# Three groups of four modulation vectors: column sums on TensorE in quarters of the array, then copied and turned

## The chip, the cores and the metric

The kernel runs on one core of a Trainium2 chip. The metric is the device time of one execution in microseconds (us), lower is better. The engines are TensorE (PE), VectorE (DVE), ScalarE (ACT), GpSimd (POOL) and SyncE (SP), which issues the weight transfers.

## What is computed

One call runs three transformer layers over 256 tokens of 1024 features, batch 1: a sparse-attention mixer (here "nsa"), a dilated-attention mixer ("dil"), and a block of feed-forward, hybrid mixer (convolution and a gated delta rule) and feed-forward. Before each sublayer the tokens are normalised and then modulated by vectors that depend on one conditioning row `c`:

```python
mod = silu(c) @ w_ada + b_ada            # 1024 -> 3 * 1024 (or 9 * 1024)
shift, scale, gate = split(mod, 3)
h = rms_norm(x, g) * (1.0 + scale) + shift
x = x + gate * mixer(h)
```

Shifts, scales and gates are halves of 512 columns here; each half is a "vector" with a number n from 0 to 29, n % 6 below 4 being a shift or a scale, 4 and 5 a gate. All is float32.

## The kernel before

**Weights.** SP streams all weights in units of 128 x 1024 numbers through a ring of six slots. A unit of a projection is split by ACT into a rounded part (`w_hi`, L572) and by DVE into the remainder (`w_lo`, L577). PE runs a projection (`gemm_steps`, L599) in four such units for 1024 inputs; per unit and token tile (there are two) there are four products with the rounded weights (L618, L620: high and low part of the activations) and two with the remainder (L633), so 48 products of 512 columns for one output of 512 columns. The remainder products wait for DVE's L577.

**Vectors.** A vector's weights come through the same ring, and DVE multiplies and adds them up in eight steps (`ada_step`, L760 and L766) into one of four accumulators `ada_acc` of 128 x 512; `acc_slot` (L125) says which: n % 4, but 2 for vector 5. What is left is the sum over the 128 partitions. `ada_sum` (L786) does it on PE: for a shift or scale, four products with a column of ones (L797), each with 128 columns of the accumulator as the stationary operand and one moving column, which puts the 512 sums on 128 partitions x 4 columns of bank 7; for a gate, one product of 512 columns (L800) into bank 6. `ada_collect` (L824) on DVE then adds the bias and writes `mod_shift` or `mod_scale` (L842, L847, L848). Vectors 6 to 9, 12 to 15 and 24 to 27 (`TOGETHER`, L46) are collected together: the collect waits until all four are summed. Before the first step of a vector, `ada_step` waits on `ada_summed` until the vector that had the same accumulator before is summed (L748 to L750); vector 5 has that of vector 6.

**Where the three groups are summed.** Vectors 6 to 9 and 12 to 15 in `by_halves` (L1681), which PE runs for the first half of the output projections `nsa_out` and `dil_out`: 16 steps, the turns (128x128 transposes, L709) of the second half of the attention output, and then

```python
            for n in vectors:
                for _ in range(8):
                    next(steps)
                ada_sum(pe, n)
            for _ in steps:
                pass
```

so the fourth sum stands behind all 48 steps. Vectors 24 to 27 are summed in `mix_pe` (L2474 to L2484) in the first half of `b_out`, the first of them right behind the turns at step 24 and then six steps between two.

**DVE around them.** The engine runs its queue in order. In `nsa_dve` (L1545 to L1551): the gate of the second half, remainders, the split of the turned second half (`turned_left_dve`, L1124), remainders up to the second unit of the next output (`stream_ahead`, L1548), eight steps of vector 5, the collect of vectors 6 to 9; then `residual_half_dve` (L910, the gated sum L918), two remainders, the collect of gate 5 (L853), the second half's gated sum (L944), and the norm: squares on ACT (L957), a power on POOL (L990), a scale row on DVE (L1006 or L1008), turns with it on PE (L1020), shift on ACT (L1032), split on DVE (L1041, L1043). In `dil_dve` (L1906 to L1910) it is the same without a vector, in `mix_dve` (L2265 to L2280) the collect up to 28 stands behind the merge of `b_out` (L2275). POOL adds the gated sums to `x` (L927), starting from DVE's L918.

**PE around them.** `into_norm` (L1087) runs the second half of the output projection tile by tile, with the sum of vector 5 eight steps in for the first layer, and the turns of the norm between its steps. `fill` (L1082) issues products that nothing reads.

Of the kernel before, what the change touches and what calls it, by code (L numbers as in the profile page):

```python
# [43 lines left out]
SUMS = 4  # L44
FFN_ADAS = {"ffn1": {j: 15 + j for j in range(1, 9)}, "ffn2": {1: 28, 2: 29}}
TOGETHER = {n: range(a, a + 4) for a in (6, 12, 24) for n in range(a, a + 4)}  # L46
COLLECTED_BEFORE = {7: 6, 8: 6, 9: 6, 11: 10, 12: 10, 13: 10, 25: 24, 26: 24, 27: 24, **{n: n - 1 for n in range(17, 24)}, 29: 28}
TURN_IN_UNIT = 12
TURN_BEHIND = (16, 10, 4)
# [70 lines left out]
def ready_count(n):  # L120

    return ADA_ORDER.index(n) + 1


def acc_slot(n):  # L125

    return 2 if n == 5 else n % SUMS
# [276 lines left out]
def build(nc, A, const_ap, out, last_block=2):  # L404
    ctx = ExitStack()
    with ctx:
# [3 lines left out]
        def sem(name):  # L410
            return ctx.enter_context(nc.semaphore(name))
# [88 lines left out]
        c_ready = sem("c_ready")  # L500
        bias_cleared = sem("bias_cleared")
        ada_summed = sem("ada_summed")
        mod_ready = sem("mod_ready")
        dve_chain = sem("dve_chain")
        x_half, x_full = sem("x_half"), sem("x_full")
# [274 lines left out]

        def sum_columns(n):
            if n in TOGETHER:
                return bank[7][:, 4 * (n % 6):4 * (n % 6) + 4]
            return bank[n] if n < SUMS else bank[7]

        def ada_sum(pe, n):  # L786

            _, units = plan.outputs["ada", n]
            pe.wait_ge(ada_units, plan.units[units[-1]][2] + 1)
            if n >= SUMS:  # L790
                first = TOGETHER[n][0] if n in TOGETHER else n
                pe.wait_ge(mod_ready, ready_count(4) if n == 5 else ready_count(first) - 1)
            acc = ada_acc[:, acc_slot(n), :]
            sums = sum_columns(n)
            if n % 6 < 4:
                for c in range(4):
                    mm = pe.matmul(sums[:, c:c + 1], acc[:, c * P:(c + 1) * P], ones[:, 0:1],  # L797
                                   start=True, stop=True)
            else:
                mm = pe.matmul(bank[6][:, :], ones, acc, start=True, stop=True)  # L800
            mm.then_inc(ada_summed, 1)

        def ada_direct(pe, n, first, last):

# [342 lines left out]
        def turned_left_dve(dve, name, banks, pair=None):  # L1147

            for b in banks:
                await_turn(dve, name, b)  # L1150
                left_rest(dve, name, b, turn_bank(name, b), pair or lhs_pair)
# [241 lines left out]
        def nsa_dve(dve, link):  # L1393
# [151 lines left out]
            gated(1)  # L1545
            stream_to("dve", out_units[2])
            turned_left_dve(dve, "nsa_o", range(2, 4))
            stream_ahead("dve", "nsa_out", 0)  # L1548
            for kk in range(KC):
                ada_beside(5, kk)  # L1550
# [130 lines left out]
        def by_halves(pe, stage, name, ready, src, products, vectors):  # L1681
# [10 lines left out]
                next(steps)  # L1692
            pe.wait_ge(o_ready, ready + 2)
            turn_tokens(pe, name, src, range(2, 4))
            for n in vectors:
                for _ in range(8):
                    next(steps)
                ada_sum(pe, n)
            for _ in steps:
                pass  # L1700

# [138 lines left out]
        def dil_dve(dve, link):  # L1840
# [65 lines left out]
            gated(1)  # L1906
            stream_to("dve", out_units[2])
            turned_left_dve(dve, "dil_o", range(2, 4))
            stream_ahead("dve", "dil_out", 0)
            ada_collect_up_to(16)  # L1910

# [235 lines left out]
        def mix_dve(dve, link):  # L2147
# [117 lines left out]
            b_units, m_units = plan.outputs["b_out", 0][1], plan.outputs["mix_out", 0][1]  # L2265
            stream_to("dve", b_units[2])
            gained_left_dve(dve, "y_b", (2, 3), dn_gain)
            dve.wait_ge(d["y"], 2 * DN_HEADS)
            for j in range(2):
                for tt in range(TT):  # L2270
# [121 lines left out]
        def mix_pe(pe):  # L2392
# [83 lines left out]
                next(steps)  # L2476
            pe.wait_ge(d["y"], 2 * DN_HEADS)
            turn_tokens(pe, "y_b", lambda tt, c: y_b[:, tt, c, :], (2, 3))
            for n in range(24, 28):
                ada_sum(pe, n)  # L2480
                for _ in range(6):
                    next(steps)
            for _ in steps:
                pass  # L2484
            steps = gemm_steps(pe, "b_out", 1, from_lhs, "y_b", 512)
# [624 lines left out]
```

## Time and profile before

| | |
|---|---|
| median of 3 runs | 1175.96 us (1175.91 to 1179.25) |
| the profiled execution | 1179.17 us |
| its span, from first to last instruction | 1177.4 us |
| mean granted clock of TensorE | 0.987 |
| PE busy | 1102.1 us (94%) |
| DVE busy | 855.3 us (73%) |
| ACT busy | 549.7 us (47%) |
| POOL busy | 149.6 us (13%) |

All times in the rows are from the start of the span. A float32 product of the program shows as two matmul records (`x8` for the four products of one sum), a turn as one. In a timeline the columns are start, duration, engine, line, operation, output <- inputs, shapes and count; in brackets at the end the idle time of the engine before it and what ended it. A record's end is modelled and overlaps the next record, so what a group of products costs is read from starts: from its own start to that of a later product.

### The profile page before, as it was taken

How to read it: one execution, taken by the hardware profiler on the slowest of the kernel's cores; microseconds unless marked ns; L12 is line 12 of the kernel's file. 1: busy time of each engine (PE TensorE's matmuls, PEld its weight loads, DVE VectorE, ACT ScalarE, POOL GpSimd, SP SyncE). 2: the span in 40 equal slices, each digit the busy share in tenths (PEclk: the TensorE clock that was granted, in tenths of full speed). 3: DMA queues.
4: the chain of work that ended last, by engine and by line, in shares of the span. 5: the costliest groups of instructions: out<-in, count | busy, mean ns of one | idle time of the engine just before them, and what ended most of it. 6: DMA issues, size and time to landing. Idle time of an engine off the chain costs nothing.

```text
span 1177.4 us, 19654 instructions
## 1 busy us (share of the span) xinstructions
PE 1102.1 (94%) x7522; PEld 926.6 (79%) x7522; DVE 855.3 (73%) x1432; ACT 549.7 (47%) x989; POOL 149.6 (13%) x108
## 2 busy tenths in 40 slices
PE   5798899999999999999999999898988999999997
PEld 5676588787677788878778887888888877888886
DVE  5867788798895899965499847757585566865554
ACT  1253565534655534444477655542241435444442
POOL 0010131131412000001000002006050120000020
PEclk9999899999999999999999999998989999999999
DMA  8875445478654699965464644931011345955561
GB/s 319 292 269 199 133 127 192 149 260 289 220 181 143 205 345 346 343 216 182 128 220 148 196 162 134 314 107 57 20 37 39 108 152 169 340 174 185 187 181 61
DMA packets 143390, 221.57 MB, mean 188 GB/s; under 512 B 10851, under 2 KB 66616, under 8 KB 143170
## 3 DMA queue, kind: packets, MB, share of 16 engines
q1 hardware_dynamic: 140532, 216.39, 55.6%
q10 hardware_dynamic: 2765, 3.93, 1.0%
q8 instruction: 60, 0.98, 0.3%
q14 instruction: 33, 0.26, 0.1%
HBM read 219.24 MB, written 1.05 MB: 187 GB/s over the span
## 4 chain that ended last, share of the span: by engine, by line
PE 59%; DVE 4%; issue 2%; ACT 2%; POOL 1%; DMA 1%; POOLq 0%; ACTq 0%; DVEq 0%
PE bank L618 16%; PE bank L633 15%; PE bank L620 15%; PE bank L2569 5%; PE bank L709 2%; PE bank L2682 1%; PE bank L1020 1%; PE bank L2586 1%; DMA ring<-in_w_in 1%; DVE w_parts L577 1%; PE bank L797 0%; PE bank L800 0%; ACT left_tmp L1032 0%; DVE ada_acc L766 0%; ACT w_parts L572 0%
## 5 line engine op out<-in xcount | busy, mean ns | idle before, releaser
L572 ACT CAST w_parts<-ring 128x1024 fp32r<-128x1024 f32 (+2 forms) x288 | 290.0, 1036 | 237.3 <-DMA ring<-in_w_ffn_up 71.0
L577 DVE TENSOR_TENSOR w_parts<-ring,w_parts 128x1024 fp32r<-128x1024 f32 (+2 forms) x276 | 338.7, 1265 | 82.4 <-ACT w_parts L572 75.8
L618 PE MATMUL bank<-w_parts,lhs_hi 128*128 128x512 f32 (+2 forms) x960 | 382.6, 399 | 11.5 <-issue 5.4
L620 PE MATMUL bank<-w_parts,lhs_lo 128*128 128x512 f32 (+2 forms) x960 | 373.5, 389 | 0.0
L633 PE MATMUL bank<-w_parts,lhs_hi 128*128 128x512 f32 (+2 forms) x960 | 262.4, 392 | 6.5 <-DVE w_parts L577 6.5
L618 PEld LDWEIGHTS bank<-w_parts,lhs_hi 128*128 128x128 f32 x960 | 181.7, 189 | 50.2 <-issue 9.8
L633 PEld LDWEIGHTS bank<-w_parts,lhs_hi 128*128 128x128 f32 x960 | 179.3, 189 | 44.7 <-DVE w_parts L577 10.2
L620 PEld LDWEIGHTS bank<-w_parts,lhs_lo 128*128 128x128 f32 x960 | 181.9, 190 | 31.6 <-issue 1.0
L766 DVE SCALAR_TENSOR_TENSOR ada_acc<-ring,c_act,ada_acc 128x512 f32<-128x512 f32 x203 | 166.9, 822 | 15.1 <-DMA ring<-in_ada_w 3.6
L618 PE MATMUL bank<-w_parts,up_hi 128*128 128x512 f32 x176 | 68.7, 391 | 0.0
L620 PE MATMUL bank<-w_parts,up_lo 128*128 128x512 f32 x176 | 68.5, 389 | 0.0
L927 POOL TENSOR_TENSOR x<-x,xn 128x512 f32<-128x512 f32 x10 | 17.6, 1780 | 390.3 <-DVE xn L918 390.3
L709 PEld LDWEIGHTS bank<-const,arena 128*128 128x128 f32 (+2 forms) x318 | 37.4, 141 | 17.0 <-issue 5.4
L709 PE MATMUL bank<-const,arena 128*128 128x128 f32 (+2 forms) x318 | 45.2, 274 | 5.7 <-issue 1.3
L633 PE MATMUL bank<-w_parts,up_hi 128*128 128x512 f32 x176 | 48.5, 390 | 0.0
L2132 DVE SCALAR_TENSOR_TENSOR arena<-arena,cols 128x256 f32<-128x256 f32 x96 | 42.2, 481 | 1.9 <-ACT arena L2122 0.5
L2011 DVE TENSOR_TENSOR arena<-arena,bank 128x256 f32<-128x256 f32 x44 | 17.4, 418 | 34.7 <-ACT arena L2023 34.4
L2023 ACT ACTIVATE arena<-bank 128x256 f32<-128x256 f32 x44 | 15.8, 380 | 53.6 <-PE bank L633 52.9
L2569 PE MATMUL bank<-arena 64*64 64x64 f32 x960 | 33.9, 223 | 6.5 <-issue 6.5
L577 POOL TENSOR_TENSOR w_parts<-ring,w_parts 128x1024 fp32r<-128x1024 f32 x12 | 30.7, 2560 | 66.3 <-ACT w_parts L572 66.3
L618 PEld LDWEIGHTS bank<-w_parts,up_hi 128*128 128x128 f32 x176 | 33.0, 188 | 6.8
L620 PEld LDWEIGHTS bank<-w_parts,up_lo 128*128 128x128 f32 x176 | 33.1, 188 | 6.8
(360 smaller groups left out, 1366.2 us busy)
## 6 DMA issues: line engine op xcount, KB each, us to landing
ring<-in_w_ffn_up SPq DMA_DIRECT2D x176, 256.0 KB, 4.2
ring<-in_w_ada SPq DMA_DIRECT2D x72, 512.0 KB, 5.3
ring<-in_ada_w SPq DMA_DIRECT2D x48, 512.0 KB, 4.8
ring<-in_w_ffn_down SPq DMA_DIRECT2D x44, 512.0 KB, 4.5
ring<-in_w_in SPq DMA_DIRECT2D x44, 512.0 KB, 4.6
ring<-in_dil_w_in SPq DMA_DIRECT2D x32, 512.0 KB, 4.4
ring<-in_nsa_w_in SPq DMA_DIRECT2D x20, 512.0 KB, 4.8
ring<-in_w_in SPq DMA_DIRECT2D x20, 416.0 KB, 4.4
```

What stands on the lines that cost most here:

```text
L572: eng.copy(hi, raw).then_inc(hi_ready, 1)
L577: eng.tensor_tensor(lo, raw, hi.bitcast(F32), ALU.subtract).then_inc(lo_ready[who], 1)
L618: pe.matmul(b, x_hi, w, start=(k0 + k == 0), stop=False)
L620: mm = pe.matmul(b, x_lo, w, start=False, stop=False)
L633: mm = pe.matmul(bank[2 * plan.pair[o] + tt][:, 0:n], x_hi, lo[:, k * n:(k + 1) * n], start=False, stop=last_k)
L709: mm = pe.transpose(bank_of_turn(i)[0:mout, col:col + kin], src, ident[0:kin, 0:kin])
L766: ins = dve.scalar_tensor_tensor(acc, w, s, acc, ALU.mult, ALU.add)
L927: pool.tensor_tensor(x[:, tt, A_HALF], x[:, tt, A_HALF], y_gated[:, tt, :], ALU.add).then_inc(x_half, 1)
L2011: dve.tensor_tensor(up_h[:, j % 2, tt, :], up_a[:, j % 2, tt, :], gemm_bank(name + "_up", j, tt)[:, 256:512], ALU.mult).then_inc(bank_free ...
L2023: act.activation(up_a[:, j % 2, tt, :], gemm_bank(name + "_up", j, tt)[:, 0:256], ACT.Silu).then_inc(silu_done, 1)
L2132: ins = dve.scalar_tensor_tensor(a, p[:, h, tap:tap + T], tap_weight(b, tap, h), a, ALU.mult, ALU.add)
L2569: mm = pe.matmul(out[half, m * HALF:(m + 1) * HALF], left[half, m, :], right(half, m), start=True, stop=True)
```

## The change

The four vectors of a group are summed at once by `four_sums`: four products with 32 columns of ones as the stationary operand and a whole accumulator of 512 columns as the moving one, each into its own quarter (32 partitions) of bank 6. DVE copies the bank into the accumulator of the group's last vector (`four_rows`), and PE turns the copy in four blocks into bank 7 (`four_turned`), each turn counting one `ada_summed`. The collect reads the same sums from other columns of bank 7. `four_sums` stands right behind the turns, waits for the DVE steps of all four vectors and, as before, for the earlier collects; `four_turned` stands 20 steps later (behind step 36 in `by_halves`, behind step 44 in `b_out`). DVE's copy stands behind the split of the turned second half, ahead of the remainders that follow.

```diff
+TOGETHER_AT = {6: 0, 12: 1, 24: 2}
...
         def sum_columns(n):
             if n in TOGETHER:
-                return bank[7][:, 4 * (n % 6):4 * (n % 6) + 4]
+                return bank[7].rearrange("p (c q) -> p q c", q=P)[:, 32 * acc_slot(n), :]
...
+        def four_sums(pe, first):
+            for n in range(first, first + 4):
+                pe.wait_ge(ada_units, plan.units[plan.outputs["ada", n][1][-1]][2] + 1)
+            pe.wait_ge(mod_ready, ready_count(first) - 1)
+            for j in range(4):
+                mm = pe.matmul(bank[6][32 * j:32 * j + 32, :], ones[:, 0:32], ada_acc[:, j, :], start=True, stop=True)
+            mm.then_inc(four_summed, 1)
+        def four_rows(dve, first):
+            dve.wait_ge(four_summed, TOGETHER_AT[first] + 1)
+            dve.tensor_copy(ada_acc[:, acc_slot(first + 3), :], bank[6][:, :]).then_inc(four_copied, 1)
+        def four_turned(pe, first):
+            pe.wait_ge(four_copied, TOGETHER_AT[first] + 1)
+            for c in range(4):
+                pe.transpose(bank[7][:, c * P:(c + 1) * P], ada_acc[:, acc_slot(first + 3), c * P:(c + 1) * P],
+                             ident).then_inc(ada_summed, 1)
...
             turned_left_dve(dve, "nsa_o", range(2, 4))
+            four_rows(dve, 6)
             stream_ahead("dve", "nsa_out", 0)
...
-            for n in vectors:
-                for _ in range(8):
-                    next(steps)
-                ada_sum(pe, n)
+            four_sums(pe, vectors[0])
+            for _ in range(20):
+                next(steps)
+            four_turned(pe, vectors[0])
             for _ in steps:
                 pass
...
             turned_left_dve(dve, "dil_o", range(2, 4))
+            four_rows(dve, 12)
             stream_ahead("dve", "dil_out", 0)
...
             gained_left_dve(dve, "y_b", (2, 3), dn_gain)
+            four_rows(dve, 24)
             dve.wait_ge(d["y"], 2 * DN_HEADS)
...
-            for n in range(24, 28):
-                ada_sum(pe, n)
-                for _ in range(6):
-                    next(steps)
+            four_sums(pe, 24)
+            for _ in range(20):
+                next(steps)
+            four_turned(pe, 24)
             for _ in steps:
                 pass
```

## Rows read from the trace of the kernel before

**Rows 1.** Chain of waits that ended last, shares of the span by engine.
```profile
PE 59%; DVE 4%; issue 2%; ACT 2%; POOL 1%; DMA 1%; POOLq 0%; ACTq 0%; DVEq 0%
```
**Rows 2.** The same chain in order of time (start, us, what), four projection steps.
```profile
942.33 0.91 PE bank L633 x4
```
**Rows 3.** Timeline of PE, nsa_out.
```profile
195.53 0.95 PE L797 MATMUL bank<-const,ada_acc 128*128 128x1 f32 x8
...
196.66 0.40 PE L620 MATMUL bank<-w_parts,lhs_lo 128*128 128x512 f32 x1
...
211.79 0.73 PE L633 MATMUL bank<-w_parts,lhs_hi 128*128 128x512 f32 x2 [0.57 <-DVE w_parts L577]
```
**Rows 4.** Busy time by windows, nsa_out: us, DVE busy (records), PEclk, DMA, GB/s.
```profile
195.50:212.30 16.80, 16.05 (x22) 1.00 0.84 282
```
**Rows 5.** Timeline of DVE, nsa_out.
```profile
195.51 3.50 DVE L577 TENSOR_TENSOR w_parts<-ring,w_parts 128x1024 fp32r<-128x1024 f32 x3
198.93 0.75 DVE L758 SCALAR_TENSOR_TENSOR ada_acc<-ring,c_act,rows 128x512 f32<-128x512 f32 x1
...
207.58 4.16 DVE L577 TENSOR_TENSOR w_parts<-ring,w_parts 128x1024 fp32r<-128x1024 f32 x2
...
212.55 0.69 DVE L944 TENSOR_TENSOR xn<-bank,gate_row 128x512 f32<-128x512 f32 x1 [0.22 <-PE bank L633]
```
**Rows 6.** Timeline of PE, dil_out.
```profile
352.21 0.48 PE L618 MATMUL bank<-w_parts,lhs_hi 128*128 128x512 f32 x1
...
363.16 0.48 PE L618 MATMUL bank<-w_parts,lhs_hi 128*128 128x512 f32 x1
...
369.87 0.73 PE L633 MATMUL bank<-w_parts,lhs_hi 128*128 128x512 f32 x2 [0.56 <-DVE w_parts L577]
```
**Rows 7.** Timeline of DVE, dil_out.
```profile
363.34 0.23 DVE L842 TENSOR_TENSOR mod_shift<-bank,cols 128x4 f32<-128x4 f32 x2 [5.74 <-PE bank L797]
...
364.44 1.29 DVE L918 TENSOR_TENSOR xn<-bank,gate_row 128x512 f32<-128x512 f32 x2
365.65 4.17 DVE L577 TENSOR_TENSOR w_parts<-ring,w_parts 128x1024 fp32r<-128x1024 f32 x2
370.64 0.69 DVE L944 TENSOR_TENSOR xn<-bank,gate_row 128x512 f32<-128x512 f32 x1 [0.82 <-PE bank L633]
```
**Rows 8.** Timeline of PE, b_out.
```profile
932.05 0.47 PE L618 MATMUL bank<-w_parts,lhs_hi 128*128 128x512 f32 x1 [0.52 <-ACT lhs_hi L1130]
...
940.34 0.40 PE L618 MATMUL bank<-w_parts,lhs_hi 128*128 128x512 f32 x1
```
**Rows 9.** Timeline of DVE, b_out.
```profile
940.15 1.29 DVE L2275 TENSOR_TENSOR arena<-arena,bank 128x512 f32<-128x512 f32 x2 [3.96 <-PE bank L633]
```
**Rows 10.** Timeline of PE, four products in quarters of the array (L2426).
```profile
708.60 0.39 PE L620 MATMUL bank<-w_parts,lhs_lo 128*128 128x512 f32 x1
708.92 0.64 PE L2426 MATMUL bank<-arena,one_column 128*32 128x256 f32 x8
...
709.83 0.40 PE L620 MATMUL bank<-w_parts,lhs_lo 128*128 128x512 f32 x1
```
**Rows 11.** Timeline of PE, one float32 product of 512 columns (L800) between steps.
```profile
206.51 1.02 PE L800 MATMUL bank<-ada_acc,const 128*128 128x512 f32 x2
...
207.60 0.39 PE L620 MATMUL bank<-w_parts,lhs_lo 128*128 128x512 f32 x1
```
**Rows 12.** Timeline of PE, one group of four turns between steps.
```profile
273.49 0.60 PE L709 MATMUL bank<-const,arena 128*128 128x128 f32 x4
...
274.15 0.40 PE L620 MATMUL bank<-w_parts,lhs_lo 128*128 128x512 f32 x1
```
**Rows 13.** Groups by line and shape: copies of 128x512 from PSUM on DVE.
```profile
L722 DVE COPY arena<-bank 128x512 f32<-128x512 f32 x5 | 3.4, 688 | 2.8 <-PE bank L709 2.8
```
**Rows 14.** Busy time by windows, two stretches: us, PE busy (records), PEclk, DMA, GB/s.
```profile
750.00:755.00 5.00, 2.70 (x14) 1.00 0.97 337
795.00:810.00 15.00, 11.98 (x292) 0.77 0.24 72
```

More of the change, by code:

```diff
@@ L502, in build @@
         ada_summed = sem("ada_summed")
+        four_summed, four_copied = sem("four_summed"), sem("four_copied")
         mod_ready = sem("mod_ready")
```

## The prediction, made before the changed kernel ran

> **What bounds the kernel now.** I read the chain of waits first. It belongs to TensorE (PE) for 59% and to VectorE (DVE) for 4% of the span [rows 1]; it breaks off in the norm behind dil_out, so for nsa_out and dil_out I followed the waits by hand in the timelines of both engines. In a stretch without waits one step of a projection (a 512-column product) costs 0.91 / 4 = 0.228 us [rows 2]. I call that a step; an output of 1024 inputs has 48 of them. The change touches three places that have the same code on PE and very different neighbours.
>
> In nsa_out a sum (eight records, four float32 products of one column) starts at 195.53, and the second step behind it starts at 196.66, so it takes 1.13 - 0.23 = 0.90 us of PE [rows 3]. But PE isn't what ends this stage: at 211.79 it waits for the DVE's remainder of the last weight unit [rows 3], and DVE has no gap that counts, 16.05 us busy of 16.8 [rows 4], from the remainders at 195.51 over the eight steps of vector 5 from 198.93 to the two slow remainders of 207.58 (2.08 us each, GpSimd adds beside them); the gated sum at 212.55 waits 0.22 for PE, which had just waited for DVE [rows 5]. **Here DVE bounds.**
>
> In dil_out it's the other way round. From the first step behind the turns (352.21) to the first step of the next output (363.16) lie 10.95 us, of which 32 steps are 7.3 and the four sums 3.65, 0.91 each [rows 6]. DVE sits idle for 5.74 us until the fourth sum, and only then runs the collects, the gated sum at 364.44 and the remainders of 365.65 to 369.82 [rows 7], for which PE waits 0.56 at 369.87 [rows 6], and a wait of the same length stands at the weight unit before. **Here the last sum bounds DVE, and DVE then bounds PE.**
>
> In b_out PE bounds alone. The first step behind the first sum starts at 932.05, held for 0.52 by the left operand from ScalarE (and the DVE remainder behind it), and the next output starts at 940.34: 8.29 us, of which 24 steps are 5.46 and 0.09 a restart, so 2.74 for three sums [rows 8]. DVE idles 3.96 before 940.15 and waits for PE [rows 9]. PE's granted clock is 1.00, the 2.4 GHz level, in nsa_out [rows 4].
>
> **What goes.** Per group sixteen products, 32 records: 4 x 0.90 = 3.6 us of PE. The last of the four sums in nsa_out and dil_out stood behind step 48; the new turns stand behind step 36, 12 steps earlier.
>
> **What comes, on PE.** Four quarter products of 512 columns. No such product of 512 columns is in the trace; the nearest are four of 256 columns in quarters: from the step at 708.60 to the second step behind them at 709.83 are 1.23 us, less two steps 0.78 [rows 10]. A single 512-column float32 product on the whole array costs 207.60 - 206.51 - 0.23 = 0.86 [rows 11], so 256 columns more are 0.43. Bounds: 0.78 (the width is free) and 4 x 0.86 = 3.4 (the quarters run one after another). Eight records of quarters start within 0.57 us, less than the 0.86 that two such products would need in series, so they run side by side; I take 0.78 + 0.43 = 1.2. Then four turns of 128x128, which stand in the trace as one group: 274.15 - 273.49 - 0.23 = 0.43 [rows 12]. Together 1.63 instead of 3.65: **2.0 us of PE saved per group.**
>
> **What comes, on DVE.** A copy of 128x512 from PSUM, 0.688 us [rows 13], with the gap to its neighbour 0.72; up to 1.2 where GpSimd works beside it, by the ratio 2.08 to 1.17 of the remainders [rows 5]. It never waits for the quarters: they start right behind the turns whose results DVE is still splitting when they are done.
> The Trainium skill, page "TensorEngine Tiling (Array Packing)", section Performance Considerations, speaks against the change here: tiling makes TensorE faster but not the emptying of PSUM, and after a fourfold gain the copy may become the bottleneck. By that rule the sum would be three copies on the path, about +2.2 us, instead of the sum below. The trace agrees in nsa_out, where DVE is full, and not in the other two, where DVE idles.
>
> **What moves, place by place.**
> nsa_out: the copy sits behind the last left split and ahead of the remainder of 195.51. Everything that DVE does up to 211.74 moves by 0.72. A second wait hides here: the accumulator of vector 5 is that of vector 6, and the first step of 5 waits until 6 is counted as summed. Before, that was at step 24; now it is counted with the first turn, behind step 36. PE: the steps behind the turns begin 8 steps before 195.53, at 193.65; +1.2 quarters, +20 steps gives 199.4, and the first turn is out at about 199.7. DVE wants the step at 198.93 + 0.72 = 199.65 [rows 5]. A tie; I count 0.75 in all, bounds 0.72 and, with quarters in series, 3. PE comes to the next output 2.0 us earlier and spends it: first it waits for vector 5's sum (whose DVE steps end later now), then for both remainders. What was 211.79 becomes 212.54, and the gated sum, ScalarE's squares, GpSimd's power and the norm's turns follow in single file. **+0.75.**
>
> dil_out: DVE copies in its gap and nothing is behind it that PE needs soon. The turns end at 352.2 + 1.2 + 20 steps + 0.43 = 358.4, five us before the old fourth sum. The collects (1.1 us) are over before the output is ready; the output ends 2.05 earlier, at 361.1, its first tile 0.25 before that, so the gated sum starts at 360.9 instead of 364.44. The last remainder ends 5.38 us behind that start, as in 364.44 to 369.82: 366.3. PE comes to it at 361.1 + 20 steps and restarts = 366.4. Both waits of 0.56 are gone, and 369.87 becomes 366.4. The gated sum of the next half, which waited for PE at 370.64 [rows 7], and GpSimd's adds, which start from the first gated sum, move as much. **-3.4**; bounds -2.05 (the waits stay) and -3.5 (GpSimd's own shift).
>
> b_out: the quarters start where the first sum stood and end 1.2 later, at about 931.6, before the left operand that PE waits for anyway: they are hidden as the first sum was; without that cover they would cost 0.3 more than it. Left on the path are 0.43 for the turns against 2.74. **-2.3**; bounds -1.5 and -2.4. DVE's copy moves the remainders of 0.72 into its idle 3.96.
>
> **Sum:** +0.75 - 3.4 - 2.3 = -4.95 us. The profiled execution, 1179.17 us with a span of 1177.4, would be 1174.2 with a span of 1172.4. It lies 3.2 over the median of the three runs, 1175.96, and at their upper end (1175.91 to 1179.25); from the median the sum gives **1171.0**.
>
> **Rivals.**
> 1. *The quarters run one after another* (the change doesn't do what it says): 2.25 us more per group. The first turn in nsa_out comes out at 201.9, DVE waits 2.2 ahead of vector 5's first step, place +2.95; dil_out keeps -1.2, b_out -0.3. Sum +1.4: **1177.4**, slower. It decides once the quarters take over 1.3 us. Against it stand the quarters of [rows 10]. 6%.
> 2. *The copy ends every wait.* Were DVE full in all three places, PE's savings would become waits and each copy would count: +2.2, **1178.2**, with copies of 1.2 even 1179.6. For it nsa_out, against it the gaps of [rows 7, 9]. 6%. The rule of the Trainium skill named above is this case.
> 3. *The clock.* In nsa_out PE would idle some 3.3 us in the eight before 212.5: the 0.57 of before, the 2.0 saved and the 0.75 of delay. After a stretch of this kind at 795 the granted clock went to the 1.2 GHz level, 0.77 in the mean of 15 us, or 3.45 us lost; but with 2.70 of 5 us busy at 750 it stayed at 1.00 [rows 14], and nsa_out would keep about as much. Price up to 3.45: **1174.4**. 8%.
> 4. *In dil_out only PE's own saving arrives*, as something else holds the remainders: -2.05 for -3.4, **1172.4**. 10%.
> 5. *The runs' own two levels*: the median falls on the upper one, **1174.2**. 10%.
>
> **The numbers.** 60% for the forecast. Some 0.3% (3.5 us) is what a measurement of this kernel can tell from no change. Faster by more than that: the forecast and a fifth of case 4, 62%. Within it: cases 3, 5, the rest of 4 and half of 1 and 2, 31%. Slower: the upper ends of 1 and 2 and what I overlook, 7%. The range goes from 1169.0 (all bounds at their best) to 1174.8, over cases 3 to 5; 1 and 2 stay outside.
>
> **What would show it.** Eight quarter records within about 1.0 us; no one-column products of vectors 6 to 9, 12 to 15, 24 to 27; in nsa_out PE's wait for the last remainder grown from 0.57 to several tenths more or split over two waits, ending 0.75 later; DVE's first step of vector 5 at most 0.2 late; in dil_out DVE's idle time ended by PE's output and no longer by a sum, and PE's two waits gone; in b_out about 6.0 us from the first step to the next output (5.46 + 0.09 + 0.43). If nsa_out loses more than 1.5 us, or dil_out gains under 2, the sum is wrong.

## The result and the profile after

The changed kernel takes **1165.8 us** (median of 4 runs, 1164.13 to 1166.04) where the kernel before, run beside it, takes 1177.61 (1175.91 to 1180.15): a ratio of **0.9896** (95% interval 0.9869 to 0.9923), so 11.8 us faster. The forecast was 1171.0 with a range of 1169.0 to 1174.8. The profiled execution took 1165.85 us with a span of 1164.0.

The chain that ended last is of little use for a comparison this time. In the changed kernel it can be followed back over a smaller part of the span than in [rows 1]:

```profile
PE 24%; DVE 2%; issue 1%; ACT 1%; POOL 0%; POOLq 0%; ACTq 0%; DVEq 0%
```

So I compared stages instead: the start of the same PE product at both ends of a stage, in both traces, and the difference of the two lengths.

| stage | forecast, us | first trace after less first trace before, us |
|---|---|---|
| start to 150 | 0 | +0.4 |
| nsa_out | +0.75 | **+0.9** |
| dilated attention, 300 to 324 | 0 | **-2.0** |
| dil_out | -3.4 | **-3.4** |
| weight-bound stretch, 728 to 783 | 0 | -0.9 |
| delta rule, 783 to 910 | 0 | **-6.0** |
| b_out | -2.3 | **-2.3** |
| all else | 0 | within 0.2 in all |
| span | -4.95 | -13.4 |

The three places moved nearly as forecast. Nearly 9 us came from stages that the change does not touch. Not all of that is the change's: a second trace of the kernel before (before_again, below) differs from the first, with the same code, by -1.6 up to 150, by -2.0 from 300 to 324, by +1.5 from 375 to 450 and by +1.9 from 728 to 783, but by only 0.1 in the delta rule.

**nsa_out.** First three rows of the kernel before that neither [rows 3] nor the prediction shows: the turns, the second step behind them, and a wait of PE ahead of the one of 0.57.

```profile
192.82 1.03 PE L709 MATMUL bank<-const,arena 128*128 128x128 f32 x8
...
193.93 0.40 PE L620 MATMUL bank<-w_parts,lhs_lo 128*128 128x512 f32 x1
...
209.56 0.72 PE L633 MATMUL bank<-w_parts,lhs_hi 128*128 128x512 f32 x2 [0.19 <-DVE w_parts L577]
```

Timeline of PE after the change (answers to rows 3; columns as there). From the start of the turns to the second step behind them there are now 2.30 us (193.25 to 195.55) instead of 1.11, so the quarters cost 1.19, counted as in [rows 10]; 0.99 of that lie behind their own start, and most of the rest is that they start later behind the turns than a step did. The new turns cost 200.59 - 199.93 - 0.23 = 0.43. PE then waits three times, 1.65, 1.16 and 0.56, where it waited twice, 0.19 and 0.57:

```profile
193.25 1.03 PE L711 MATMUL bank<-const,arena 128*128 128x128 f32 x8
194.22 1.06 PE L811 MATMUL bank<-ada_acc,const 128*32 128x512 f32 x8
195.21 0.50 PE L620 MATMUL bank<-w_parts,lhs_hi 128*128 128x512 f32 x1
195.55 0.40 PE L622 MATMUL bank<-w_parts,lhs_lo 128*128 128x512 f32 x1
...
199.93 0.60 PE L823 MATMUL bank<-const,ada_acc 128*128 128x128 f32 x4
...
200.59 0.40 PE L622 MATMUL bank<-w_parts,lhs_lo 128*128 128x512 f32 x1
...
206.76 1.13 PE L802 MATMUL bank<-ada_acc,const 128*128 128x512 f32 x2 [1.65 <-DVE ada_acc L768]
...
210.88 0.73 PE L635 MATMUL bank<-w_parts,lhs_hi 128*128 128x512 f32 x2 [1.16 <-DVE w_parts L579]
...
213.11 0.73 PE L635 MATMUL bank<-w_parts,lhs_hi 128*128 128x512 f32 x2 [0.56 <-DVE w_parts L579]
```

Timeline of DVE there (answers to rows 5). The turns ahead of the place start 0.43 later than before (193.25 against 192.82). Counted from them, the remainders behind the copy start 0.44 later (196.38 against 195.51), vector 5 starts 0.87 later (200.23 against 198.93), and the gated sum 0.90 later (213.88 against 212.55). Vector 5 waits 0.37 for the first turn, so the turns decide when it starts; by these rows a shorter copy would only have made DVE wait longer for them (no run tried it):

```profile
195.78 0.68 DVE L817 COPY ada_acc<-bank 128x512 f32<-128x512 f32 x1
196.38 3.48 DVE L579 TENSOR_TENSOR w_parts<-ring,w_parts 128x1024 fp32r<-128x1024 f32 x3
200.23 0.75 DVE L760 SCALAR_TENSOR_TENSOR ada_acc<-ring,c_act,rows 128x512 f32<-128x512 f32 x1 [0.37 <-PE bank L823]
...
208.89 4.16 DVE L579 TENSOR_TENSOR w_parts<-ring,w_parts 128x1024 fp32r<-128x1024 f32 x2
...
213.88 0.69 DVE L967 TENSOR_TENSOR xn<-bank,gate_row 128x512 f32<-128x512 f32 x1 [0.22 <-PE bank L635]
```

**dil_out.** In the kernel before the turns start at 351.42 (not shown in [rows 6]):

```profile
351.42 1.03 PE L709 MATMUL bank<-const,arena 128*128 128x128 f32 x8
```

PE (answers to rows 6): from the start of the turns to the next output there are 9.88 us (350.63 to 360.51) instead of 11.74 (351.42 to 363.16), so PE saves 1.86. The product that waited 0.56 at 369.87 starts at 365.69, and no wait of that size is left: it stands 0.42 behind the step ahead of it, 0.19 more than a step. From the turns that is 15.06 us instead of 18.45, so 3.39 less:

```profile
350.63 1.04 PE L711 MATMUL bank<-const,arena 128*128 128x128 f32 x8
351.60 1.06 PE L811 MATMUL bank<-ada_acc,const 128*32 128x512 f32 x8
...
360.51 0.39 PE L620 MATMUL bank<-w_parts,lhs_hi 128*128 128x512 f32 x1
...
365.27 0.39 PE L622 MATMUL bank<-w_parts,lhs_lo 128*128 128x512 f32 x1
365.69 0.73 PE L635 MATMUL bank<-w_parts,lhs_hi 128*128 128x512 f32 x2
```

DVE (answers to rows 7): the collect starts at 357.94 instead of 363.34. What ends DVE's wait ahead of the gated sum at 360.26 is PE's output (L635) and no sum any more, and the next half's gated sum starts at 366.46 instead of 370.64:

```profile
357.94 0.23 DVE L865 TENSOR_TENSOR mod_shift<-bank,cols 128x4 f32<-128x4 f32 x2 [0.70 <-PE bank L823]
...
360.26 1.29 DVE L941 TENSOR_TENSOR xn<-bank,gate_row 128x512 f32<-128x512 f32 x2 [1.17 <-PE bank L635]
361.46 4.17 DVE L579 TENSOR_TENSOR w_parts<-ring,w_parts 128x1024 fp32r<-128x1024 f32 x2
366.46 0.69 DVE L967 TENSOR_TENSOR xn<-bank,gate_row 128x512 f32<-128x512 f32 x1 [0.82 <-PE bank L635]
```

**b_out.** PE (answers to rows 8): 6.00 us from the first step to the next output instead of 8.29. The turns stand at 925.64:

```profile
921.02 0.47 PE L620 MATMUL bank<-w_parts,lhs_hi 128*128 128x512 f32 x1 [0.31 <-issue]
...
925.64 0.60 PE L823 MATMUL bank<-const,ada_acc 128*128 128x128 f32 x4
...
927.02 0.39 PE L620 MATMUL bank<-w_parts,lhs_hi 128*128 128x512 f32 x1
```

DVE (answers to rows 9) idles 1.24 instead of 3.96 ahead of the merge, and still waits for PE:

```profile
926.81 1.28 DVE L2301 TENSOR_TENSOR arena<-arena,bank 128x512 f32<-128x512 f32 x2 [1.24 <-PE bank L635]
```

**The delta rule**, which the forecast left out. Its length runs from the product that waits 1.07 for DVE to the first turn behind it. Timeline of PE in the kernel before (not shown ahead of the prediction): 137.39 us from the first row to the last. The row in the middle is what to see: a product of L2569 starts after 1.63 us of idle time that ends with "issue", that is, with nothing that the profile shows. Three more such stalls stand at 835.18 (1.75), 891.21 (1.53) and 904.26 (1.64).

```profile
782.80 0.45 PE L2586 MATMUL bank<-arena,const 128*128 128x256 f32 x1 [1.07 <-DVE arena L2263]
...
821.95 0.51 PE L2569 MATMUL bank<-arena 64*64 64x64 f32 x10 [1.63 <-issue]
...
920.19 0.66 PE L709 MATMUL bank<-const,arena 128*128 128x128 f32 x4 [0.35 <-DVE arena L2789]
```

The same of the changed kernel: 131.41 us. The largest such stall is 0.74; one more, of 0.39, is over 0.25.

```profile
777.79 0.67 PE L2612 MATMUL bank<-arena,const 128*128 128x256 f32 x2 [1.07 <-DVE arena L2288]
...
815.70 0.51 PE L2595 MATMUL bank<-arena 64*64 64x64 f32 x10 [0.74 <-issue]
...
909.20 0.55 PE L711 MATMUL bank<-const,arena 128*128 128x128 f32 x3 [0.35 <-DVE arena L2815]
```

### The profile page after: what moved, and what is told of

It reads as the page before. It is cut to its first block and busy times, and to the rows that moved or that the text cites. A ratio compares the mean times of both kernels' runs of the same rounds, so it can differ in the third digit from the quotient of the medians.

```text
span 1164.0 us, 19531 instructions
## 1 busy us (share of the span) xinstructions
PE 1095.0 (94%) x7462; PEld 917.3 (79%) x7462; DVE 855.5 (73%) x1435; ACT 549.7 (47%) x989; POOL 149.7 (13%) x108
## 5 line engine op out<-in xcount | busy, mean ns | idle before, releaser
L635 PE MATMUL bank<-w_parts,lhs_hi 128*128 128x512 f32 (+2 forms) x960 | 259.9, 389 | 5.5 <-DVE w_parts L579 5.5
L635 PEld LDWEIGHTS bank<-w_parts,lhs_hi 128*128 128x128 f32 x960 | 178.0, 188 | 42.5 <-DVE w_parts L579 8.8
L635 PE MATMUL bank<-w_parts,up_hi 128*128 128x512 f32 x176 | 48.4, 390 | 0.0
L620 PEld LDWEIGHTS bank<-w_parts,up_hi 128*128 128x128 f32 x176 | 33.0, 188 | 6.8
L635 PEld LDWEIGHTS bank<-w_parts,up_hi 128*128 128x128 f32 x176 | 33.0, 188 | 6.8
```

The source lines that it names most:

```text
L620: pe.matmul(b, x_hi, w, start=(k0 + k == 0), stop=False)
L635: mm = pe.matmul(bank[2 * plan.pair[o] + tt][:, 0:n], x_hi, lo[:, k * n:(k + 1) * n], start=False, stop=last_k)
```

## The experiments

The DMA view of a stretch lists the queue "instruction". In the delta rule of the kernel before it moved 19 packets, 0.31 MB, so 16 KB each. The Trainium skill, page "Advanced Engine Details and Errata", section ISA Cache, says that a sequencer holds its instructions in pieces of 16 KB, which are 256 instructions; the packets' size agrees. The change shortens PE's stream: the page of the profile counts x7462 matmuls and as many weight loads instead of x7522, and there are six waits fewer, so 42 instructions go per group (20 matmuls, 20 weight loads, 2 waits), and 84 ahead of the delta rule. Hence **theory A**: the place of the delta rule in these pieces decides how often PE runs dry there.

All runs in one table. "Waits" are PE instructions on semaphores that were reached long before, put in the first feed-forward's up projection; they do nothing but move the stream, and their number is counted in the traces. "Delta" is the length defined above; "issue" is the idle time that ended with nothing visible, of the 1920 products of the delta rule's main line (L2569 before, L2595 after) on lane_mem and arena, from the view of groups by line.

| run | edit | median beside before, us | ratio (interval) | delta, us | issue, us |
|---|---|---|---|---|---|
| before | | | | 137.4 | 6.7 |
| before_again | none | 1177.44 / 1178.76 | 0.9981 (0.9964 to 0.9998) | 137.4 | 8.0 |
| before_third | none | 1177.08 / 1179.83, one run each | | 137.0 | 7.6 |
| p256_before | before + 257 waits | 1179.49 / 1178.76 | 1.0 (0.9982 to 1.0019) | 139.1 | 6.3 |
| only6 | nsa_out's group alone + 42 | 1180.06 / 1179.37 | 1.0006 (0.9983 to 1.0029) | 139.4 | 6.7 |
| only12 | dil_out's group alone + 42 | 1173.64 / 1179.37 | 0.9955 (0.9935 to 0.9976) | 137.0 | 6.9 |
| pad_after | changed + 84 | 1172.57 / 1179.37 | 0.9941 (0.9916 to 0.9966) | 136.5 | 7.4 |
| only24 | b_out's group alone | 1174.89 / 1178.76 | 0.997 (0.995 to 0.9991) | 132.4 | 3.1 |
| only24_again | the same | 1174.36 / 1179.83, one run each | | 133.2 | 2.8 |
| p64_before | before + 64 | 1167.8 / 1179.83, one run each | | 129.3 | 0.0 |
| p128_before | before + 128 | 1170.74 / 1179.83, one run each | | 130.5 | 0.5 |
| pad_before | before + 172 | 1172.64 / 1179.37 | 0.9948 (0.9926 to 0.997) | 132.3 | 1.9 |
| no6_plain | nsa_out old, rest new | 1169.11 / 1177.82 | 0.9928 (0.9902 to 0.9954) | 133.3 | 1.7 |
| after | | 1165.8 / 1177.61 | 0.9896 (0.9869 to 0.9923) | 131.4 | 1.1 |
| after_again | the changed kernel | 1165.81 / 1177.82 | 0.9902 (0.9876 to 0.9928) | 130.9 | 1.1 |
| p256_after | changed + 257 | 1169.38 / 1177.82 | 0.9928 (0.9903 to 0.9954) | 132.8 | 0.4 |
| no6 | nsa_out old, rest new, + 214 | 1165.52 / 1177.82 | 0.99 (0.987 to 0.993) | 131.9 | 1.4 |
| lean | before, short weight transfers | 1172.03 / 1176.02 | 0.996 (0.9941 to 0.9979) | 131.7 | 0.5 |
| no6_p106 | nsa_out old, rest new, + 106 | 1165.37 / 1176.02 | 0.9909 (0.9887 to 0.9931) | 129.6 | 0.0 |
| p149_after | changed + 149 | 1164.13 / 1176.02 | 0.9908 (0.9884 to 0.9931) | 129.5 | 0.0 |

before_again is the kernel before itself, and its interval leaves out 1: medians of this kernel that differ by 0.2% tell nothing.

**Does the place in the stream matter?** The edit of the waits, as all runs with waits have it (the list's length sets the number):

```diff
-                    gemm(pe, name + "_up", j, from_lhs, norm, 512)
+                    for _ in gemm_steps(pe, name + "_up", j, from_lhs, norm, 512):
+                        if name == "ffn1" and j >= 2 and pads:
+                            pads.pop()
+                            pe.wait_ge(c_in, 48)
+                            pe.wait_ge(first_const_in, 16)
+                            pe.wait_ge(x_in, 16)
```

pad_after gives the changed kernel the old place back, pad_before gives the kernel before the new one (172 more is 84 fewer by a whole piece of 256).

> The changed kernel, with 84 instructions on PE more that only wait for semaphores long set, spread over steps of ffn1_up outputs 2 and on, so that every PE instruction of the delta rule stands at the same place of PE's instruction stream as in the kernel before. Theory A (where the instruction blocks of 16 KB begin decides the gaps that no engine releases): the gaps of 1.5 to 1.75 us at four places of the delta rule come back, +3.8 us against the changed kernel, about 1169.6, and up to 1171.5 if the clock falls again at the start of the delta rule. Theory B (the times at which the stages come decide, or the change itself): the pads are hidden beside the products, 1165.8 and the short gaps stay.

> The kernel before, with 172 such waiting instructions on PE in the same place, which moves the delta rule to the place within its 16 KB blocks that it has in the changed kernel. Theory A: the four gaps shrink as in the changed kernel, -3.8 us, about 1173.8, or 1172 if the clock also holds at the start of the delta rule. Theory B: 1177.6 as the kernel before, gaps as before.

Both came out on A's side. Groups by line of pad_after, then of pad_before, in the stretch 783 to 912 (count, busy time, mean ns, idle time before and what ended it): the stalls come back with the 84 waits, and the large ones go with the 172. The times moved by more than A's 3.8: pad_after lies 6.8 below before, where the changed kernel lies 11.8 below, and pad_before lies 6.7 below.

```profile
L2602 PE MATMUL bank<-lane_mem 64*64 64x64 f32 x960 | 33.0, 221 | 1.3 <-issue 0.9 <-DVE lane_mem L2793 0.3
L2602 PE MATMUL bank<-arena 64*64 64x64 f32 x960 | 33.0, 218 | 6.5 <-issue 6.5
```

```profile
L2576 PE MATMUL bank<-lane_mem 64*64 64x64 f32 x960 | 33.1, 221 | 0.9 <-issue 0.6 <-DVE lane_mem L2767 0.3
L2576 PE MATMUL bank<-arena 64*64 64x64 f32 x960 | 32.5, 218 | 1.3 <-issue 1.3
```

**Is it the place modulo 256, or any added instruction?**

> The kernel before with 257 fulfilled waits on PE ahead of the delta rule: by theory A its place in pieces of 256 instructions is that of before again. Theory A: the stalls of 1.5 to 1.75 us stand at the matmuls where they stand in the kernel before, the delta rule takes as long as there within 1.5 us, and the time is 0 to 1.5 us above before. Rival F (added waits or any displacement speed the delta rule up, as 172 waits did): 4 to 6 us below before, and no such stalls.

> The changed kernel with 257 fulfilled waits on PE ahead of the delta rule: its place in pieces of 256 instructions is the changed kernel's again, one piece later. Theory A (what counts is the place modulo 256): no stall of 1.5 us returns in the delta rule, and the time is that of after_again plus what the waits cost by themselves, 0 to 1.5 us. Rival F (every instruction added to the stream costs, or any displacement does): 84 waits cost the changed kernel some 5 us, so 257 cost 5 us or more over after_again, and stalls of 1.5 us stand in the delta rule.

p256_before is A's in every point: stalls of 1.36 to 1.91 at the old products, same time. p256_after has A's trace (no stall over 0.4, 132.8 us), but its median lies 3.6 above after_again's where A allowed 1.5. The intervals overlap, so its time decides nothing; the profiled execution was the fastest of the seven, at 1162.79.

The traces of all runs show the boundary itself. Counted over all of PE's traced instructions (matmuls, weight loads and waits on semaphores) from the first one, each of the 54 idle times over 0.25 us that end with "issue" in the delta rule, in 17 of 20 traces, stands 193 to 195 instructions behind a multiple of 256; the other three, p64_before, no6_p106 and p149_after, have none.

**One group alone.** In each run the other groups keep the four `ada_sum` calls; only6 and only12 have 42 waits, so that the delta rule keeps its old place.

```diff
-TOGETHER_AT = {6: 0, 12: 1, 24: 2}
+TOGETHER_AT = {6: 0}
```

> Only the group in nsa_out is changed, and 42 waiting instructions on PE in ffn1_up keep the delta rule where it was in the instruction stream. By the prediction's step the stage loses 0.9 us as in the changed kernel. Theory C (the delay of nsa_out moves the dilated attention against the transfers, and the steps of the vectors no longer collide with GpSimd's remainder there): PE's wait of 1.4 us near 321 is gone, -2.0, so 1176.5 in all. Theory D (that wait comes and goes by itself from run to run): it is there as before, 1178.5.

> Only the group in dil_out is changed, with 42 waiting instructions likewise. By the prediction's step the stage gains 3.4 to 3.5 us: 1174.1. If the clock at the start of the delta rule depends on when the stage comes, up to 1.7 more, 1172.4. If something in the rest of the kernel takes it back: 1177.6.

> Only the group of b_out in the new way. It stands behind the delta rule, so nothing ahead of it moves in the instruction stream. Theory A: the stretch of b_out is 2.3 us shorter (as forecast and as in the other traces), nsa_out and dil_out are as before, the stalls of the delta rule stand where they stood, and the time is 2.3 us below before, ratio 0.998. Rival E (part of the change's other gain hangs on b_out): 4 us or more below, ratio under 0.9966.

nsa_out alone costs: 0.9 in its trace, and 0.7 between the medians, within the uncertainty. The wait near 321 is missing in its trace, as theory C asked; before_again, below, decides that. dil_out alone gives 3.4 in its trace; the medians differ by 5.7, but the interval (2.8 to 7.7) takes 3.4 in. b_out alone gives 2.3 in its trace. Over all traces with the group in the new way (six, nine and ten of them) each of these three differences stays within 0.1 us.

only24 brought a surprise that spoke **against A in its strict form**. Its stream is that of before up to b_out, yet the two stalls of the delta rule's second pass are missing. Was that chance?

> The kernel with b_out's group alone once more, for a second profile: in the first one two of the four stalls of the delta rule were missing, although its instruction stream is that of before up to there. Theory A (the place decides, one execution may deviate): three or four of the stalls of 1.2 to 1.9 us stand at the matmuls of before. Rival U (something in this kernel removes them): the two of the second pass are missing again.

> The kernel before, a third profile of it. Theory A: the four stalls of the delta rule stand. Theory S: the wait of 1.4 us near 321 stands or not, as chance has it. Rival R (the stalls come and go from one execution to the next whatever the place): at least two of the four are missing.

They are missing again, and all four stand in the third trace of before. So in the two executions that were profiled something besides the place decided. Whether it does in every execution is not shown: two stalls fewer and b_out's 2.3 would be some 6 to 7 us, but the median of only24 lies 3.9 below before (interval 1.1 to 5.9).

**Other places.**

> The kernel before with 64 fulfilled waits on PE ahead of the delta rule, a quarter of a piece. Theory A: the stalls stand at other matmuls than in before, each some 3 us earlier, and the delta rule takes 0 to 5.5 us less than in before. Rival R: they stand at the old matmuls or come and go without order.

> The kernel before with 128 fulfilled waits, half a piece, 44 short of the place at which 172 waits removed the stalls. Theory A: the stalls stand at other matmuls than in before and than with 64, and the delta rule takes 0 to 5.5 us less; if it goes smoothly with the place, between the lengths with 64 and with 172. Rival R: no order.

> The same without the waits: 42 instructions fewer ahead of the delta rule than before, half of what the whole change takes out. dil_out and b_out give -5.9 us. Theory A: the boundaries of the pieces fall on matmuls half way between those of before and of after, so the stalls stand at other matmuls than in either, and cost between 0 and 3.7 us: 5.9 to 9.6 below the runs of before, ratio 0.992 to 0.995. Rival F (fewer instructions alone count): the stalls stay at the matmuls where they were before, and half of the 3.7 is gained.

With 64 waits there is no stall left, with 128 one of 0.31; the length does not go smoothly with the place (129.3, 130.5, 132.3 and 139.1 for 64, 128, 172 and 257). In no6_plain the stalls stand at other products than in either kernel, two at L2602 (0.89, 0.84) and two at L2669 (1.29, 0.94). The kernel before with 64 waits took 1167.8 in its single run, only 2 us more than the changed kernel.

**What fills the boundary?** The DMA view of the kernel before, 813.5 to 819.5: while one weight transfer of 512 KB runs, no instruction packet moves. In 817.4 to 820.6 one does. By the packets' own times the last three start at 809.81, 813.45 and 819.61, so the third comes 6.2 us behind the second, where 3.6 lie between the first two.

```profile
q1 hardware_dynamic: 261, 0.52, 29.4%
...
ring<-in_w_b_out SPq DMA_DIRECT2D x1, 512.0 KB
```

```profile
q1 hardware_dynamic: 269, 0.52, 55.2%
q8 instruction: 1, 0.02, 1.7%
```

Busy time by windows there (PE, PEld, DVE, ACT, POOL, PEclk, DMA share, GB/s): the DMA engines are busy for 0.80 of 817.4 to 819.6; behind that the packet lands, and PE, which has meanwhile run out, does almost nothing until 821.95.

```profile
817.40:819.60 2.20, 2.20 (x82) 2.20 (x80) 1.37 (x2) 0.02 (x1) 1.28 (x2) 1.00 0.80 236
819.60:820.40 0.80, 0.71 (x24) 0.58 (x20) 0.69 (x1) 0.00 (x0) 0.00 (x0) 1.00 0.07 20
820.40:822.00 1.60, 0.06 (x2) 0.05 (x2) 0.00 (x0) 0.00 (x0) 0.00 (x0) 1.00 0.02 5
```

That gave **theory W**: PE's next piece queues behind weight transfers. It predicts that the stalls go when the transfers do, with the stream left alone. The edit, on the kernel before, leaves out seven eighths of eight weight units, so its output is not the reference's (`b0` is the first unit of b_out):

```diff
+                    if b0 - 2 <= u < b0 + 6:
+                        dst, src = dst[0:16], src[0:16]
                     sp.dma_start(dst, src).then_inc(landed[u % RING], 16)
```

> The kernel before, in which eight weight transfers that run during the delta rule (the two last of the modulation, the six first of b_out) bring only 16 of their 128 partitions; the rest of these ring slots keeps older data, so those units' products are not the reference's. PE's instruction stream and its place are those of before. Theory W (PE's next piece of instructions is fetched by the same DMA engines and queues behind weight transfers of 2.2 to 5.6 us, and the place only decides whether a fetch falls behind one): the stalls of 1.2 to 1.9 us are gone or under 0.8, and the delta rule takes 4 to 6.5 us less. Theory A alone (the boundary itself costs at these matmuls, the weights have nothing to do with it): all four stalls stand, and the delta rule is as long as in before within 1.5 us.

W holds and A by itself falls: the place says where PE needs its next piece, and the transfers say what that costs. Groups by line of lean: 0.5 us of idle time in the place of 6.7, and the delta rule is 5.7 us shorter; the median lies 4.0 below before (interval 2.5 to 6.9). In the same stretch of its DMA view (813.5 to 820) two instruction packets move beside the short transfer:

```profile
L2569 PE MATMUL bank<-lane_mem 64*64 64x64 f32 x960 | 33.8, 225 | 0.0
L2569 PE MATMUL bank<-arena 64*64 64x64 f32 x960 | 33.5, 221 | 0.5 <-issue 0.5
```

```profile
q1 hardware_dynamic: 48, 0.07, 3.0%
q8 instruction: 2, 0.03, 2.3%
```

The two rows of the kernel before, for comparison:

```profile
L2569 PE MATMUL bank<-lane_mem 64*64 64x64 f32 x960 | 34.2, 226 | 0.2 <-issue 0.2
L2569 PE MATMUL bank<-arena 64*64 64x64 f32 x960 | 33.9, 223 | 6.5 <-issue 6.5
```

**The wait near 321.** In the first trace of before PE waits 1.40 for DVE there, and the stage is 2.0 us longer.

> The kernel before itself, for its scatter. Same time within 0.2%. Theory S (the wait of 1.4 us near 321 and the number of clock drops in the delta rule belong to one execution, not to the code): the wait may be missing here, as in the variant with 172 waits whose code is the same up to there; the stalls of the delta rule stand where they stood. Rival T (the wait belongs to the old code): it stands here again with 1.2 to 1.5 us, and some 2 us of the change's gain are then its own.

S holds, and T and only6's theory C fall. Timeline of DVE in the first trace of before, then in that of before_third: the same steps of a vector run 2.95 and 3.51 us in the one, 0.75 and 2.09 in the other. The wait stands in pad_after and p256_before too, and in no other trace. So it belongs to single executions, and the 2.0 us of the first table are no gain of the change.

```profile
312.29 2.95 DVE L766 SCALAR_TENSOR_TENSOR ada_acc<-ring,c_act,ada_acc 128x512 f32<-128x512 f32 x1
...
315.63 3.51 DVE L766 SCALAR_TENSOR_TENSOR ada_acc<-ring,c_act,ada_acc 128x512 f32<-128x512 f32 x2
```

```profile
310.73 0.75 DVE L766 SCALAR_TENSOR_TENSOR ada_acc<-ring,c_act,ada_acc 128x512 f32<-128x512 f32 x1
...
312.97 2.09 DVE L766 SCALAR_TENSOR_TENSOR ada_acc<-ring,c_act,ada_acc 128x512 f32<-128x512 f32 x2
```

**The whole again, and versions without its weak part.**

> The changed kernel itself again, beside runs of the kernel before. Theory A (the three places give -5.0 us, the shorter PE instruction stream gives -3.7 by removing instruction stalls in the delta rule, and nothing else comes from the change): 8.7 us below the median of the runs of before beside it, ratio 0.9926. Theory E (a further 3 us, by the clock or by collisions, is the change's own as well): 11.8 below, ratio 0.990. In the profile A wants PE gaps ended by nothing visible of at most 0.9 us each in the delta rule, as in the first profile of the changed kernel.

> dil_out and b_out in the new way, nsa_out in the old one, with 214 fulfilled waits so that the delta rule begins at the changed kernel's place modulo 256. By the trace nsa_out costs 0.9 us in the new way and the waits 0 to 1.2, so the time lies within 1 us of after_again's. In the profile the stretch of nsa_out ends 0.9 earlier against what stands before it, and the delta rule has no stall of 1.5 us. If nsa_out's change were worth something (theory C of the first runs turned round), the time would be 1 to 3 us above.

> dil_out and b_out in the new way, nsa_out in the old one, and 106 fulfilled waits, so that the delta rule begins at the place of the kernel before with 64 waits, where no stall was left. By the traces: -3.4, -2.3, and -6 to -8 in the delta rule with its clock: 11.5 to 13.5 us below before, 1 to 2 below the changed kernel, at 1163.5 to 1166 beside 1178. Rival: single executions scatter too much to tell it from the changed kernel.

> The changed kernel with 149 fulfilled waits, delta rule at the same place as in the one with 106. By the traces 0.9 us above that one for nsa_out, and 0 to 2 us below the changed kernel; no stall of over 0.5 us in the delta rule.

after_again repeats the result, and lies nearer to E (0.990) than to A (0.9926, just inside its interval): A's term of 3.7 us was too small, as the table's lengths show (below). no6 confirms in its trace that nsa_out's stretch keeps its old length, and its time is the changed kernel's. no6_p106 and p149_after have no stall left, and their delta rule is some 1.5 us shorter than in the changed kernel. Their ratios, 0.9909 and 0.9908, are not better than its 0.9896 and 0.9902, so the "1 to 2 us below" was not found, nor the 0.9 us between the two of them (1165.37 and 1164.13): no version was measured faster than the changed kernel.

## Why the prediction was wrong

**Held.** The quarters run side by side: rival 1 falls, eight records start within 0.99 us, and the price is 1.19 for the 1.2 taken; the turns cost 0.43 as taken. PE's saving in dil_out was 1.86 for 2.0. dil_out gave -3.4 and b_out -2.3, each as forecast, with the signs named: no PE wait of 0.56, DVE's gap ended by the output, 6.00 us in b_out. Rival 4 falls with them.

**Held with a wrong size.** nsa_out cost +0.9 for +0.75. The tie that the forecast saw went to the turns: the copy moved DVE by 0.44 where 0.72 was taken, and vector 5 then waited 0.37 for the first turn where at most 0.2 was allowed. PE's waits did split, over three products, 3.37 us in all, as rival 3 counted them; the granted clock stayed at 1.00 from 195.21 to 213.20, so rival 3 falls. Rival 2 falls as well. The Trainium skill's page "TensorEngine Tiling (Array Packing)", section Performance Considerations, has the copy as the possible bottleneck; in nsa_out, where the prediction saw that rule agree, DVE waited for the turns behind its copy, and in dil_out and b_out it idled 0.70 and 1.24 us behind it.

**Failed: the sum.** It went straight from the three places to the total and put the rest of the program at nothing, without a reason. The change takes 84 instructions out of PE's stream ahead of the delta rule. There the fetch of PE's next piece met weight transfers at four to five points, and at the new place it mostly does not. By three traces of before (137.39, 137.45, 136.99) and two of the changed kernel (131.41, 130.93) that is 137.28 - 131.17 = **-6.1 us**, and the idle time ended by nothing visible fell by as much, from 7.4 in the mean to 1.1. The granted clock does not explain it: over the delta rule it was 0.95, 0.99 and 0.98 in the three traces of before and 0.97 in both of the changed kernel. No term and no rival of the forecast held it; all five rivals put the total above 1171.0, and so the miss lay on the side that none of them covered.

With the delta rule's term the sum is +0.9 - 3.4 - 2.3 - 6.1 = -10.9 us. Measured were 11.8 between the first medians and 12.0 in the repeat, with an interval of 8.5 to 14.6 (from 0.9876 to 0.9928 of 1177.8). The 1 us between is inside the uncertainty and not assigned.

That the time was off by 5.2 and not by more is luck: the forecast set out from a median of 1175.96, 1.65 below the one measured beside the changed kernel, and the saving itself was off by 6.9 (11.8 for 4.95). The chance wait near 321 has no part in this; its 2.0 us are in the -13.4 of the two spans, but in no term of the forecast. The lower end of the range, 1169.0, does not follow from the bounds that it names: at their best (+0.72, -3.5, -2.4) they give 1170.8.

**Open.** Why, in only24, the fetch escapes the weights in the second pass with the same stream; by the packets' times it comes earlier against them, but what moves it was not tried. In the kernel before, the packets ahead of the stalls at 891.21 and 904.26 start 3.1 us behind the issue of a weight transfer (889.02 behind 885.89, 902.07 behind 898.95). In only24 the packets beside these two transfers start 0.1 and 0.9 behind the issue, in only24_again 0.1 and 0.1. Nor is it known what fills the 1.4 us between the packet's landing (before 820.6) and PE's restart at 821.95. Kernels with the same stalls differ by up to 2.9 us in the delta rule (136.5 in pad_after to 139.4 in only6), and the granted clock goes with that. Without the idle time of the table it takes 129.1 to 130.0 us in the seven traces with a mean granted clock of 0.99 there, and 132.7 and 132.8 in the two with 0.94 (only6, p256_before). Why the clock falls in one execution and not in the next is open. And not every idle time that ends with "issue" is a fetch: one of 1.56 or 1.57 us ahead of b_out's first product stands in all 20 traces, whatever the place, also in lean.

## What to carry to other kernels

Ahead of a sum over the places that a change touches, ask what it moves for all the rest: an edit that shortens an engine's instruction stream shifts every later boundary of its 256-instruction pieces, and in a stretch of many small products beside large weight transfers that was worth more here than the edit itself. Look for idle time ended by "issue" in such a stretch, count whether it falls on one place in the pieces, and compare with a kernel whose stream is moved by idle waits before crediting an edit. One profiled execution is not a baseline for stages of 2 us: profile the kernel before twice.

## What the runs showed that was not expected

- 64 waits that do nothing, put on PE ahead of the delta rule, came with a delta rule shorter by 8.1 us (137.4 to 129.3), and the kernel before took 1167.8 instead of 1179.83, each in a single run.
- PE's instruction packets wait behind weight transfers: with seven eighths of eight transfers of 512 KB taken away, 6.7 us of stalls became 0.5.
- Four float32 products of 512 columns in quarters of the array cost 1.19 us in all, against 0.86 for one on the whole array [rows 11] and 0.78 for four of 256 columns [rows 10].
- Between repeats of one program the dilated attention differed by 2.0 us, by DVE steps of 2.95 us that elsewhere took 0.75.
